# A diffusion block on eight cores: order of the shift pieces, the row tiles and block 2 in the opening

## The diff under test

GpSimd requests the shift pieces (4 to 7) and the v weights without waiting for row tile 8; row tiles 8 to 17 are requested after piece 7 has landed, from other buffers. The rows of block 2 are transposed after the v groups of blocks 0 and 1, and evicted with scale and shift in one step; k of block 2 uses these rows and the plain weights. The four shift steps follow each other. PSUM banks are assigned anew to fit, and with them some waits.

```diff
-    unshifted = raw_units + [(0, 2, "k")]
+    unshifted = raw_units
-    hx_dve = {0: (0, 2, 4, 6), 2: (0, 1, 2, 4, 5, 6), 3: (0, 1, 4, 5), 4: (0, 1, 2, 3)}
-    x_slot = list(range(8)) + [0, 1, 2, 3, 0, 1, 4, 8, 2, 3]
-    x_after = {8: 0, 9: 1, 10: 2, 11: 3, 12: 8, 13: 9, 14: 4, 15: 7, 16: 10, 17: 11}
+    hx_dve = {0: (0, 2, 4, 6), 2: (0, 1, 2, 3, 4, 5), 3: (0, 1, 4, 5), 4: (0, 1, 2, 3)}
+    x_slot = list(range(8)) + [0, 1, 2, 3, 4, 8, 0, 1, 2, 3]
+    x_after = {8: 0, 9: 1, 10: 2, 11: 3, 12: 4, 13: 7, 14: 8, 15: 9, 16: 10, 17: 11}
...
     def pair_bank(h, b, s):
-            return {(0, "k"): 0, (0, "q"): 2, (1, "k"): 4, (2, "k"): 2, (3, "k"): 6, (2, "q"): 0, (3, "q"): 2}[b, s]
+            return {(0, "k"): 0, (0, "q"): 2, (1, "k"): 4, (2, "k"): 4, (3, "k"): 0, (2, "q"): 2, (3, "q"): 4}[b, s]
     def z0_bank(n):
-        return n if n < 6 else n - 6
+        return (2, 3, 4, 5, 0, 1, 2, 3)[n]
     def v_bank(h, b):
-        return (6, 0, 6, 0)[b] if h == 0 else 0
+        return (6, 0, 0, 2)[b] if h == 0 else 0
     def xtr_bank(b, kt):
-        if b == 3:
-            return (0, 1, 4, 5)[kt // 2], (kt % 2) * 512
-        return 4 + kt // 4, (kt % 4) * 256
+        if b < 4:
+            return (2, 3, 6, 7)[kt // 2], (kt % 2) * 512
+        return 6 + kt // 4, (kt % 4) * 256
...
     def pe_xtr(pe, t):
-        if t == 12:
-            pe.wait_ge(rope_mul.sem, rope_mul[0, 1, "k", 1])
-            pe.wait_ge(v_out.sem, v_out[0, 1, 1])
+        if t == 8:
+            pe.wait_ge(v_out.sem, v_out[0, 0, 1])
...
-    def pe_k3(pe):
+    def pe_k(pe, b):
+        bank = pair_bank(0, b, "k")
+        if b == 2:
+            pe.wait_ge(rope_mul.sem, rope_mul[0, 1, "k", 1])
         for kt in range(8):
-            if kt in hx_dve[3]:
-                pe.wait_ge(hxd_done.sem, hxd_done[3, kt])
+            if kt in hx_dve[b]:
+                pe.wait_ge(hxd_done.sem, hxd_done[b, kt])
             else:
-                pe.wait_ge(hxa_done.sem, hxa_done[3, kt])
+                pe.wait_ge(hxa_done.sem, hxa_done[b, kt])
...
     # pe_start
         pe_mod(pe, 4)
-        pe_xtk(pe, 8)
-        pe_xtk(pe, 9)
-        pe_mod(pe, 5)
-        pe_xtk(pe, 10)
-        pe_xtk(pe, 11)
         pe_zraw(pe, 3)
-        pe_mod(pe, 6)
-        pe_k2(pe, 0)
-        pe_mod(pe, 7)
-        pe_k2(pe, 1)
+        for j in range(5, 8):
+            pe_mod(pe, j)
         pe_bias(pe)
-        for b in range(3):
-            pe_v0(pe, b)
+        pe_v0(pe, 0)
+        pe_v0(pe, 1)
+        for t in range(8, 12):
+            pe_xtr(pe, t)
+        pe_k(pe, 2)
+        pe_v0(pe, 2, [0])
         for t in range(12, 16):
             pe_xtr(pe, t)
-        pe_k3(pe)
+        pe_v0(pe, 2, [1])
+        pe_k(pe, 3)
         pe_v0(pe, 3, [0])
...
     # act_start: act_sq and act_root of tiles 8 to 11 moved
-        act_rows(act, 3)
         act_raw_z(act, 3)
-        act_rows(act, 5)
-        act_rows(act, 7)
-        act_rows2(act, 3)
-        act_rows2(act, 7)
+        for kt in (3, 5, 7):
+            act_rows(act, kt)
+        act_sq(act, 8)
+        act_sq(act, 9)
+        act_root(act, 8)
+        act_v(act, 0, 0, 0)
+        act_sq(act, 10)
+        act_sq(act, 11)
+        act_root(act, 10)
+        act_v(act, 0, 0, 1)
+        act_v(act, 0, 1, 0)
         act_sq(act, 12)
-        act_v(act, 0, 0, 0)
+        act_v(act, 0, 1, 1)
+        act_hx(act, 2, 1)
...
     # dve_start
-        dve_xb(dve, 8)
-        dve_xb(dve, 9)
-        dve_shift(dve, 4)
-        dve_rows(dve, 0)
-        dve_xb(dve, 10)
-        dve_xb(dve, 11)
-        dve_xn(dve, 8)
-        dve_xn(dve, 9)
-        dve_shift(dve, 5)
-        dve_rows(dve, 2)
-        for t in range(10, 12):
-            dve_xn(dve, t)
-        dve_shift(dve, 6)
-        dve_rows(dve, 4)
-        dve_shift(dve, 7)
-        dve_rows(dve, 6)
-        for kt in (0, 1, 2):
-            dve_rows2(dve, kt)
+        for j in range(4, 8):
+            dve_shift(dve, j)
+            dve_rows(dve, 2 * j - 8)
         dve_bias(dve)
         dve_rope(dve, 0, 0, "k")
-        for kt in (4, 5, 6):
-            dve_rows2(dve, kt)
+        for t in range(8, 12):
+            dve_xb(dve, t)
         dve_rope(dve, 0, 1, "k")
+        dve_hx(dve, 2, 0)
+        dve_hx(dve, 2, 1)
         for t in range(12, 16):
             dve_xb(dve, t)
+        dve_rope(dve, 0, 2, "k")
         dve_hx(dve, 3, 0)
         dve_hx(dve, 3, 1)
         dve_xb(dve, 16)
         dve_xb(dve, 17)
-        dve_rope(dve, 0, 2, "k")
-        dve_rope_half(dve, 0, 3, "k", 0)
+        dve_rope(dve, 0, 3, "k")
         dve_hx(dve, 4, 0)
-        dve_rope_half(dve, 0, 3, "k", 1)
         dve_rope(dve, 0, 0, "q")
...
     # pool_start
         pool_wh(pool, 0, 3)
-        pool.wait_ge(d_xs[0].sem, d_xs[0][8])
         for j in range(4, 8):
             pool_wm(pool, j)
...
     # sp_start
-        sp.wait_ge(d_wm[3].sem, d_wm[3][3])
-        for t in range(8, 12):
-            sp_x(sp, t)
         sp.wait_ge(d_wm[7].sem, d_wm[7][7])
-        for t in range(12, 18):
+        for t in range(8, 18):
             sp_x(sp, t)
```

More of the change, by code:

```diff
@@ L289, in build @@
     xb_done = ev("xb_done", tiles)
-    xtk_done = ev("xtk_done", range(12))
-    xn_done = ev("xn_done", range(12))
-    xtr_done = ev("xtr_done", [(b, p) for b in (3, 4) for p in range(2)])
+    xtk_done = ev("xtk_done", range(8))
+    xn_done = ev("xn_done", range(8))
+    xtr_done = ev("xtr_done", [(b, p) for b in (2, 3, 4) for p in range(2)])
     rope_set = ev("rope_set", blocks)
@@ L379, in pair_bank @@
         if h == 0:
-            return {(0, "k"): 0, (0, "q"): 2, (1, "k"): 4, (2, "k"): 2, (3, "k"): 6, (2, "q"): 0, (3, "q"): 2}[b, s]
+            return {(0, "k"): 0, (0, "q"): 2, (1, "k"): 4, (2, "k"): 4, (3, "k"): 0, (2, "q"): 2, (3, "q"): 4}[b, s]
         return 0 if s == "k" else 2
     def xtk_bank(t):
-        return t if t < 8 else (3, 6, 2, 3)[t - 8]
+        return t
     def z0_bank(n):
-        return n if n < 6 else n - 6
+        return (2, 3, 4, 5, 0, 1, 2, 3)[n]
     def zraw_bank(n):
@@ L394, in v_bank, with ctx_bank @@
     def v_bank(h, b):
-        return (6, 0, 6, 0)[b] if h == 0 else 0
+        return (6, 0, 0, 2)[b] if h == 0 else 0
     def xtr_bank(b, kt):
-        if b == 3:
-            return (0, 1, 4, 5)[kt // 2], (kt % 2) * 512
-        return 4 + kt // 4, (kt % 4) * 256
+        if b < 4:
+            return (2, 3, 6, 7)[kt // 2], (kt % 2) * 512
+        return 6 + kt // 4, (kt % 4) * 256
+    def ctx_bank(h, j):
+        return (4 if h == 0 else 2) + j
     def zb_bank(n):
@@ L413, in pe_xtk @@
             pe.wait_ge(ident_set.sem, ident_set[0])
[L414 to L417, removed]
         pe.wait_ge(xb_done.sem, xb_done[t])
@@ L445, in pe_xtr @@
             tr = pe.transpose(psb(bank)[:, at:at + 128], xb[t % 8][:, kt * 128:(kt + 1) * 128], ident[:])
-            if kt % 4 == 3 and t in (15, 17):
+            if kt % 4 == 3 and t in (11, 15, 17):
                 tr.then_inc(xtr_done.sem, 1)
@@ L491, in pe_zraw @@
         else:
-            pe.wait_ge(xn_done.sem, xn_done[9])
+            pe.wait_ge(raw_out.sem, raw_out["z1"])
         group(pe, ps[zraw_bank(t)][:], [(wz[:, kt, dt * 128:(dt + 1) * 128], xnT[:, kt, tb * 512:(tb + 1) * 512])
                                         for kt in range(8)]).then_inc(z_mm.sem, 1)
[L496 to L503, removed]
     def pe_bias(pe):
@@ L512, in pe_bias @@
         last.then_inc(mod_mm.sem, 1)
-    def pe_k3(pe):
+    def pe_k(pe, b):
+        bank = pair_bank(0, b, "k")
+        if b == 2:
+            pe.wait_ge(rope_mul.sem, rope_mul[0, 1, "k", 1])
         for kt in range(8):
-            if kt in hx_dve[3]:
-                pe.wait_ge(hxd_done.sem, hxd_done[3, kt])
+            if kt in hx_dve[b]:
+                pe.wait_ge(hxd_done.sem, hxd_done[b, kt])
             else:
-                pe.wait_ge(hxa_done.sem, hxa_done[3, kt])
+                pe.wait_ge(hxa_done.sem, hxa_done[b, kt])
             for half in range(2):
-                if kt == 0:
+                if kt == 0 and b == 3:
                     pe.wait_ge(v_out.sem, v_out[0, 2, half])
-                last = pe.matmul(ps[6 + half][:], wh[:, 1, kt, half * 128:(half + 1) * 128],
-                                 hxT[:, kt, 1536:2048], start=(kt == 0), stop=(kt == 7))
+                last = pe.matmul(ps[bank + half][:], wh[:, 1, kt, half * 128:(half + 1) * 128],
+                                 hxT[:, kt, b * 512:(b + 1) * 512], start=(kt == 0), stop=(kt == 7))
         last.then_inc(qk_mm.sem, 1)
@@ L532, in pe_v0 @@
             pe_hx(pe, 0, 1)
-        elif b == 2 and 0 in halves:
-            pe_hx(pe, 2, 1)
         for j in halves:
@@ L542, in pe_v0 @@
             elif b == 2:
-                pe.wait_ge(v_out.sem, v_out[0, 0, j])
+                pe.wait_ge(v_out.sem, v_out[0, 1, j])
             for i in range(2):
@@ L580, in pe_part @@
                 if b == 0:
[L581 to L586, removed]
```

(49 more changed lines are left out.)

## The computation

```python
sh_x, sc_x, gt_x = ada_modulation(c[:, None, :], w_mod[l], b_mod[l])      # silu(cond) @ w_mod + b_mod, in three
hx = rms_norm(x, norm_g[l]) * (1.0 + sc_x) + sh_x
hc = rms_norm(ctx, norm_g[l]) * (1.0 + sc_c) + sh_c
kv_c = hc @ w_in[l][:, RET_QK:2 * RET_QK + RET_V]
px = split_columns(hx @ w_in[l])                  # q, k, v, z_a, u, v_g, z_b, g_a, g_b
qh, kh = axial_rope(qh), axial_rope(kh)           # 4 heads of 256
ret_f = retention_scan(qh, kh, vh, lg_f, state_f, True)
ret_b = retention_scan(reversed qh, kh, vh, lg_b, state_b, False)
y_a = head_group_norm(ret_f + ret_b, ret_norm_g) * silu(z_a)
y_b = chunk_spatial_gating(u, v_g, ...) * silu(z_b)
merged = sigmoid(g_a) * (y_a @ w_proj_a) + sigmoid(g_b) * (y_b @ w_proj_b)
x = x + gt_x * (merged @ w_out)
return rms_norm(x, final_norm_g)
```

## Where the time went without the edit

| | |
|---|---|
| time, median of 3 runs | 818.5 us |
| profiled execution: its time, its span | 817.56 us, 816.5 us |
| TensorE busy | 781.3 us, 96% |
| VectorE, ScalarE, GpSimd busy | 455.0, 412.9, 326.8 us |
| chain of waits by engine | TensorE 93%, DMA 3%, VectorE 1% |
| granted TensorE clock, 55 to 65 us | 0.83 |
| granted TensorE clock, 45 to 55 and 65 to 75 us | 1.00 |
| DMA share, 33 to 75 us | 0.95 to 1.02 |

### One profiled run, no edit

The page is one execution under the profiler, slowest core; times in us unless marked ns, Lnnn a source line. Parts: engine busy times, 40 slices in busy tenths (PEclk is TensorE's granted clock), DMA queues, the critical chain, the costliest instruction groups (busy, mean ns, idle before and its releaser), DMA issues.

```text
span 816.5 us, 15018 instructions; the slowest of 8 cores (814.5 to 816.5 us)
## 1 busy us (share of the span) xinstructions
PE 781.3 (96%) x4688; PEld 426.6 (52%) x4688; DVE 455.0 (56%) x788; ACT 412.9 (51%) x885; POOL 326.8 (40%) x415
## 2 busy tenths in 40 slices
PE   2599989999999999999999999999999999999997
PEld 2347637665666667555544455544444444444443
DVE  3358997777787888754524669941111111111676
ACT  6958667677758766876546652321111111111444
POOL 4012568644772667156613376524243412211000
PEclk9999999999999999999999999999999999999999
DMA  8998339145125222661176050002244212210595
GB/s 229 173 204 201 57 59 158 28 68 84 34 40 95 49 40 41 116 105 27 14 124 161 1 85 20 2 26 56 75 103 76 72 34 52 52 51 1 192 302 227
DMA packets 50077, 72.14 MB, mean 88 GB/s; under 512 B 36560, under 2 KB 36688, under 8 KB 48592
## 3 DMA queue, kind: packets, MB, share of 16 engines
q0 software_dynamic: 5760, 29.62, 21.9%
q1 hardware_dynamic: 44096, 41.29, 19.2%
q10 hardware_dynamic: 144, 0.26, 0.1%
HBM read 84.00 MB, written 8.40 MB: 113 GB/s over the span
## 4 chain that ended last, share of the span: by engine, by line
PE 93%; DMA 3%; DVE 1%; issue 1%; ACT 1%; SPq 0%; POOL 0%; DVEq 0%; ACTq 0%; POOLq 0%
PE ps L374 63%; PE ps L594 10%; PE ps L758 7%; PE ps L639 5%; DMA sb_wm<-wm 2%; PE ps L656 2%; PE ps L724 2%; PE ps L674 1%; PE ps L473 1%; DMA sb_xs<-x 1%; PE ps L859 1%; DVE sb_S L1461 0%; PE ps L524 0%; PE ps L445 0%; ACT sb_hcT L959 0%
## 5 line engine op out<-in xcount | busy, mean ns | idle before, releaser
L1668 DVE TENSOR_TENSOR sb_sga<-ps,sb_sga 128x512 f32<-128x512 f32 x32 | 22.1, 692 | 179.4 <-ACT sb_sgb L1255 179.4
L374 PE MATMUL ps<-sb_hxT,sb_w4s 128*128 128x512 bf16 x512 | 115.7, 379 | 0.0
L1254 ACT ACTIVATE sb_sga<-ps 128x512 f32<-128x512 f32 x32 | 19.1, 597 | 179.2 <-PE ps L374 179.2
L1881 POOL TENSOR_TENSOR sb_mT<-sb_sga,sb_sgb 128x512 bf16<-128x512 f32 x32 | 40.5, 1265 | 159.4 <-DVE sb_sgb L1669 159.4
L594 PE MATMUL ps<-sb_hxT,sb_wh 128*128 128x512 bf16 x384 | 89.7, 379 | 0.0
L374 PEld LDWEIGHTS ps<-sb_hxT,sb_w4s 128*128 128x128 bf16 x512 | 50.0, 98 | 60.2
L1734 POOL TENSOR_TENSOR sb_qfb<-sb_q,sb_qdec 128x256 bf16<-128x256 bf16 x64 | 43.3, 677 | 66.7 <-DVE sb_kS L1450 44.3
L1406 DVE TENSOR_TENSOR sb_rtmp<-ps,sb_rope 128x512 f32<-128x512 f32 x108 | 68.6, 684 | 1.1 <-PE ps L594 0.5
L1714 POOL TENSOR_TENSOR sb_k<-sb_rtmp 128x512 bf16<-128x512 f32 x32 | 40.9, 1294 | 62.6 <-DVE sb_rtmp L1403 32.5
L374 PE MATMUL ps<-sb_hxT,sb_wZ 128*128 128x512 bf16 x256 | 60.5, 379 | 0.0
L374 PE MATMUL ps<-sb_yaT,sb_w4s 128*128 128x512 bf16 x256 | 60.5, 379 | 0.0
(11 more groups left out here) (189 smaller groups left out, 1440.2 us busy)
## 6 DMA issues: line engine op xcount, KB each, us to landing
sb_xs<-x SPq DMA_DIRECT2D x32, 512.0 KB, 7.1
sb_wh<-wh POOLq DMA_DIRECT2D x16, 512.0 KB, 9.2
sb_w4s<-w POOLq DMA_DIRECT2D x8, 1024.0 KB, 10.4
y<-sb_xs SPq DMA_DIRECT2D x15, 512.0 KB, 3.5
sb_wm<-wm POOLq DMA_DIRECT2D x12, 512.0 KB, 15.8
sb_wst<-wout SPq DMA_DIRECT2D x8, 512.0 KB, 8.3
sb_wU<-wB POOLq DMA_DIRECT2D x1, 2048.0 KB, 16.0
sb_wV<-wB POOLq DMA_DIRECT2D x1, 2048.0 KB, 17.0
```

Source lines behind the costliest of these rows:

```text
L374: last = pe.matmul(out, l, r, start=(i == 0), stop=(i == len(pairs) - 1))
L1668: dve.tensor_tensor(out=sga[n % 2][:], in0=ps[base + 2][:], in1=sga[n % 2][:], op=ALU.mult)
L1881: pool.tensor_tensor(out=mT[:, dtile, tb * 512:(tb + 1) * 512], in0=sga[n % 2][:], in1=sgb[n % 2][:], op=ALU.add).then_inc(m_done.sem, 1)
```

## A guess before measuring

TensorE was taken to bound the kernel; 3.3 us won against about 4.2 lost, and perhaps half a microsecond for a falling clock, gave 819.8 us, range 815.5 to 824.5.

## On the chip

Slower: a run takes 0.52% more time than it did.

The changed kernel takes 822.59 us (median of 4 runs, 822.22 to 823.07); the kernel before takes 818.33 us beside it. The ratio is 1.0052, 95% interval 1.004 to 1.0064: 4.3 us slower. One of the four runs of the kernel before (975.29 us) fell into a slow state that any kernel meets now and then: without it the median is 818.15 us, and in what follows medians count such runs while ratios leave them out.

What follows compares the result with a forecast made beforehand.

Steps and rivals of the forecast that it cites:

- TensorE bounds the kernel and no work goes away, so only idle or slow time can move: Whole kernel: TensorE busy 781.3 of 816.5 us; the change acts only between about 43 and 97 us.
- The old order loses 3.3 us, half of it a z group at the lower clock: Old shift steps: waits of 0.91 and 0.71 us, then eight z matmuls taking 3.54 us instead of 1.89; claimed as won.
- The shift steps take 7.5 us with 3.4 us idle: First shift group to first v group: 7.5 us, with 4.1 us of TensorE work and 3.4 us idle.
- Perhaps half a microsecond for a clock that falls again: After the shift steps: perhaps half a microsecond lost to a clock that falls again.
- VectorE is one chain behind, and block 2's keys wait about 1.3 us for it: Behind the shift steps: block 2 is evicted after block 1's rotation, so its keys wait about 1.3 us.
- Block 3's keys wait 0.4 us instead of 0.68: Ahead of block 3's keys: a wait of 0.4 us where the old order waited 0.68.
- the losses come to about 4.2 us: Sum of the new order's waits, shift steps and keys of blocks 2 and 3: about 4.2 us lost.
- Row tiles requested late could hold the v groups: Strongest slower case: late row tiles hold v groups and block 2 at low clock, about 836 us; over 2% slower: 0.02.

## Afterwards

### Why the prediction was right in direction and came out too low

The forecast was a small loss, 1.5 us, at 819.8 us in a range of 815.5 to 824.5. The kernel lost 4.3 us, from 818.3 to 822.6.

**The main cause.** The old order kept about 5.3 us of block 2's TensorE work (four tiles' transposes and its keys) between and behind the four shift groups (the small matmuls that give the shift), where it ran while VectorE and the loads prepared the next step. The change moved it behind the v groups (64 matmuls). That leaves three waits of 0.86 us, 2.6 us together, and a granted clock of 0.50 behind them on all eight cores: the v groups of blocks 0 and 1 take 8.9 to 9.9 us instead of 7.15. With three unused matmuls put into each gap the clock stayed at 1.00 on all cores, the v groups took 7.15 us, and the stretch from block 1's q group to the context groups took 43.8 us instead of 45.1 (40.8 before). So the low clock is worth 1.3 us of the 4.3, and the waits, with a new one ahead of block 2's keys, outweigh the rest of what the change wins. It wins about 1.6 us: the old waits for shift piece 5 and for a copy of block 2's rows out of PSUM.

The sum on core 7, whose clock was full in the old kernel, in that stretch: waits go from 2.73 to 4.65 us (less 1.13 and 0.49 us for the piece and the PSUM copy, plus 2.56 in the shift steps, plus 1.06 ahead of block 2's keys, less 0.08 ahead of block 3's), and the v groups cost 1.96 more. That is 3.9 of the 4.6 us by which the stretch grew on that core; the rest lies in bias, key and transpose groups that run 0.1 to 0.3 us longer each. Its v groups at full clock would not win those 1.96 us back in full, as the chain behind them then shows (below).

Point by point:

- *TensorE bounds the kernel and no work goes away, so only idle or slow time can move.* Right. The 4.3 us lie in one stretch of 45 us, and the 7.8 us behind it are the same.
- *The old order loses 3.3 us, half of it a z group at the lower clock.* Mis-sized. It was read from the slowest core; only two of eight cores had that slow z group (3.54 and 3.31 us), the other six ran it at full clock, eight matmuls in 1.89. What the change could win on these six was 1.4 to 1.6 us, half of the term.
- *The shift steps take 7.5 us with 3.4 us idle.* 7.75 to 7.78 us on all cores, but close by luck: the idle time is 2.6 us, not 3.4, and the work in between 5.2 us, not 4.1. The two errors cancel in the length, not in the loss, where only the idle time counts.
- *Perhaps half a microsecond for a clock that falls again.* This is the step that failed most: the half had no row behind it. The clock fell on every core, and the mean granted clock of every core of all four runs (0.992 to 0.994, against 0.995 to 1.000 in undisturbed runs of the old kernel) says the same. It cost 1.8 to 2.7 us in the v groups, of which holding the clock up brought back 1.3 us of the stretch. The Trainium skill, "TensorE: Matmul & The Clock Gate", section "A second HAM failure mode: psum-queue depth-cycling", tells of a kernel in which short idles between groups of matmuls were enough to make the clock swing between its levels; this trace agrees, with gaps of 0.86 us around groups of two-column matmuls.
- *VectorE is one chain behind, and block 2's keys wait about 1.3 us for it.* The wait was 0.6 to 1.3 us, and the chain does set these keys, but one link was left out: VectorE waited 1.9 us for ScalarE ahead of tiles 10 and 11, as ScalarE's squares stood behind a v copy that waited for the slow v groups. With the clock held up that was 0.8 us, and the keys waited 1.9 to 2.1 us, so the low clock lengthened the chain by 1.1 us and still hid part of its price. With 0.94 us taken out of VectorE's chain (most of the scaling of tiles 10 and 11 left out), the wait fell from 1.86 to 0.96 us.
- *Block 3's keys wait 0.4 us instead of 0.68, and the losses come to about 4.2 us.* These keys waited 0.56 to 0.84 us. The three losses as named (3.4, 1.3 and 0.4 less 0.68) add up to 4.4, a slip of 0.2 us that decides nothing.
- *Row tiles requested late could hold the v groups.* Not in the changed kernel, where ScalarE waited at most 0.15 us for a tile. But they are the next limit: with the z groups spread between the shift groups TensorE came earlier, its transposes waited up to 2.63 us behind a v copy that stood behind a late tile, and the kernel took 821.7 us, 3.5 more than the kernel before beside it. Requesting the tiles one piece earlier took these waits away, at 820.5 us, 2.7 more than the kernel before beside it.

Even with the shift waits filled or gone, the tiles early and the clock up, the stretch takes 42.3 us against 40.5 on cores of the old kernel at full clock. Two waits stay in the shift steps, 0.86 and 0.63 us, which unused matmuls fill in part, and block 2's keys wait 1.9 us; that is 3.4 us against the 1.6 that the change wins. The old kernel with only its shift steps put together took 824.7 us, as the last two shift pieces landed late (waits of 3.34 and 1.97 us on one core). Load order and shift order therefore belong together, and no run here prices either alone.

### What to carry to other kernels

Work that stands between dependent small steps is there as a cover: before you move it, write down for each step what TensorE will do in its place, and count the lower clock behind the gaps as well as the gaps. Read a loss that you hope to win back on all cores, not on the slowest alone, above all one that comes from the clock. And look for the next waiter behind the one you remove: here each repair moved the wait on, from shift steps to late tiles to VectorE's chain, and won less than its own price.

### What the runs showed of the hardware that I had not expected

- Behind three gaps of 0.86 us, around shift groups that last 0.54 us each, TensorE's clock fell to 0.50 on all eight cores in the changed kernel; with 0.67 us of each gap filled it never fell there. In the old kernel it fell behind gaps of 0.9 and 0.7 us on two cores of eight (profiled execution), and did not behind gaps of 1.13 and 0.49 us on core 7.
- Where the clock fell, it differed from core to core in one run: with the tiles requested early, the same 64 matmuls took from 7.15 to 10.05 us on the eight cores, though the waits ahead of them, 0.86 and 0.63 us, were the same on all.
- In the old load order with the shift steps put together, the last two shift pieces held TensorE 3.34 and 1.97 us at 61 and 64 us. GpSimd had requested them by 47.4 us, while SyncE's tile loads were in flight, and a piece of 512 KB took 12.8 us from request to landing (median of four). The Trainium skill, "DMA: Bandwidth & Descriptors", section "Issuing engines are not separate DMA queues", says that DMAs started by different engines run on the same 16 DMA engines and interleave. The late landing fits that, but no run here varies it alone.
